# A two-layer hybrid trunk on eight cores: the first layer's input-projection weights loaded once for both position parts of the first half

### Which function is being tuned?

```python
def even_mixer(h, w_in, conv_w, conv_b, w_r, b_r, w_i, b_i, lam, sc_conv_w, w_out):
    z = h @ w_in                                  # 1024 -> 5 x 512
    xa, ga, bg, cg, hs = jnp.split(z, [...], axis=-1)
    xa = causal_dwconv(xa, conv_w) + conv_b
    ya = rg_lru(xa, w_r, b_r, w_i, b_i, lam) * jax.nn.gelu(ga)
    yb = bg * causal_dwconv(cg * hs, sc_conv_w)
    return jnp.concatenate([ya, yb], axis=-1) @ w_out

for layer in range(DEPTH):
    hn = rms_norm(h, norm_mix_pre[layer])
    m = even_mixer(hn, ...) if layer == 0 else odd_mixer(hn, ...)
    h = h + rms_norm(m, norm_mix_post[layer])
    f = swiglu(rms_norm(h, norm_ffn_pre[layer]), ...)
    h = h + rms_norm(f, norm_ffn_post[layer])
```

### What does the change do?

A unit's index is now kept by half and channel group instead of in one variable that is renewed whenever the order changes group. In the first half, the second part (t = 1) finds the unit of t = 0 and uses it; no second unit is made, so four lru and four sc loads disappear (20 cells' worth), and the first four of each kind stay in the ring until t = 1 has read them. The planner places all later units anew. In the second half the same loads are made as before.

```diff
     def even_units(self, half, order, line, at_once=1):
-        groups = [[Step(half=half, j=j, t=t, opens=i == 0 or order[i - 1][0] != j) for i, (j, t) in enumerate(order)
-                   if i // at_once == g] for g in range(len(order) // at_once)]
+        groups = [[Step(half=half, j=j, t=t) for j, t in order[at_once * g:at_once * (g + 1)]]
+                  for g in range(len(order) // at_once)]
...
     def lru_xa(self, s):
-        if s.opens:
-            self.lru_unit = self.unit(("lru", s.j), KC * 256)
-        s["unit"] = self.lru_unit
+        if (s.half, s.j) not in self.lru_units:
+            self.lru_units[(s.half, s.j)] = self.unit(("lru", s.j), KC * 256)
+        s["unit"] = self.lru_units[(s.half, s.j)]
...
     def sc_cg(self, s):
-        if s.opens:
-            self.sc_unit = self.unit(("sc", s.j), KC * 384)
-        s["scu"] = self.sc_unit
+        if (s.half, s.j) not in self.sc_units:
+            self.sc_units[(s.half, s.j)] = self.unit(("sc", s.j), KC * 384)
+        s["scu"] = self.sc_units[(s.half, s.j)]
```

More of the change, by code:

```diff
@@ L111, in __init__ @@
         self.units = []
+        self.lru_units = {}
+        self.sc_units = {}
         self.offset = []
```

### Where does the old version spend its time?

How to read it: one execution, slowest core, us unless ns; L and a number is a source line. 1 busy time by engine, 2 the same in 40 slices (tenths; PEclk the granted TensorE clock), 3 DMA queues, 4 the chain that set the end, 5 groups by cost and what they waited for, 6 DMA issues and landing times.

```text
span 1386.2 us, 18759 instructions; the slowest of 8 cores (1377.0 to 1386.2 us)
## 1 busy us (share of the span) xinstructions
PE 1315.9 (95%) x6448; PEld 605.1 (44%) x6448; DVE 598.2 (43%) x842; ACT 512.3 (37%) x766; POOL 217.4 (16%) x492
## 2 busy tenths in 40 slices
PE   3977899999999999999999999999999999999997
PEld 2433444444444444444444444444444444444443
DVE  4877655666554345432354344432354222111122
ACT  4656863777843323222133323222133201111110
POOL 3112211100122112011022112011022002000000
PEclk9998999999999999999999999999999999999999
DMA  9999949654589329935558428935458439953042
GB/s 210 194 170 204 205 120 183 111 100 64 91 214 202 115 106 162 166 68 92 99 141 206 133 104 155 161 69 92 92 152 194 125 106 166 173 89 60 8 114 92
DMA packets 50925, 183.89 MB, mean 133 GB/s; under 512 B 5904, under 2 KB 6032, under 8 KB 50576
## 3 DMA queue, kind: packets, MB, share of 16 engines
q0 software_dynamic: 28368, 102.38, 45.3%
q1 hardware_dynamic: 22320, 80.26, 17.4%
q10 hardware_dynamic: 144, 0.05, 0.0%
HBM read 251.48 MB, written 33.55 MB: 206 GB/s over the span
## 4 chain that ended last, share of the span: by engine, by line
PE 85%; DVE 4%; issue 3%; DMA 3%; ACT 3%; POOL 1%; DVEq 0%; POOLq 0%; ACTq 0%; SPq 0%
PE psum L850 41%; PE psum L915 22%; PE psum L859 11%; PE psum L903 7%; DMA wring<-w_sc 2%; PE psum L883 2%; PE psum L925 2%; DMA WORK<-x 1%; DVE WORKB L1097 1%; DVE psum L1083 1%; POOL STAT L1249 1%; DVE A L1122 0%; POOL wring L1271 0%; DVE WORK L1087 0%; PE psum L893 0%
## 5 line engine op out<-in xcount | busy, mean ns | idle before, releaser
L850 PE MATMUL psum<-XN,wring 128*128 128x512 bf16 x2816 | 638.4, 380 | 8.9 <-DVE A L1103 5.2
L850 PEld LDWEIGHTS psum<-XN,wring 128*128 128x128 bf16 x2816 | 274.5, 98 | 337.6 <-issue 16.8
L915 PE MATMUL psum<-wring,A 128*128 128x512 bf16 x1408 | 307.3, 379 | 0.0
L1103 DVE TENSOR_TENSOR A<-A,psum 128x512 bf16<-128x512 bf16 x176 | 120.2, 685 | 296.0 <-PE psum L850 286.1
L859 PE MATMUL psum<-XN,wring 128*128 128x512 bf16 x896 | 220.3, 394 | 8.5 <-DMA wring<-w_sc 4.5
L963 ACT ACTIVATE A<-psum 128x512 bf16<-128x512 f32 x176 | 105.0, 597 | 324.5 <-PE psum L850 324.2
L1083 DVE SCALAR_TENSOR_TENSOR psum<-psum,STAT,GAIN 128x1024 f32<-128x1024 f32 x64 | 82.7, 1292 | 299.1 <-POOL STAT L1249 299.1
L915 PEld LDWEIGHTS psum<-wring,A 128*128 128x128 bf16 x1408 | 137.1, 98 | 162.1
L944 ACT ACTIVATE WORKB<-psum 128x1024 bf16<-128x1024 f32 x64 | 65.5, 1023 | 334.7 <-PE psum L915 253.8
L859 PEld LDWEIGHTS psum<-XN,wring 128*128 128x128 bf16 x896 | 88.1, 101 | 119.3 <-issue 25.2
L903 PE MATMUL psum<-wring,Y 128*128 128x512 bf16 x512 | 119.7, 388 | 10.7 <-DVE Y L1150 8.4
(11 more groups left out here) (116 smaller groups left out, 613.6 us busy)
## 6 DMA issues: line engine op xcount, KB each, us to landing
wring<-w_gu POOLq DMA_DIRECT2D x88, 512.0 KB, 16.3
hbuf<-WORK SPq DMA_DIRECT2D x48, 512.0 KB, 3.5
WORK<-hbuf SPq DMA_DIRECT2D x48, 512.0 KB, 5.2
wring<-w_dn POOLq DMA_DIRECT2D x44, 512.0 KB, 7.1
WORK<-x SPq DMA_DIRECT2D x32, 512.0 KB, 8.9
wring<-w_outs POOLq DMA_DIRECT2D x20, 512.0 KB, 7.1
wring<-w_sc POOLq DMA_DIRECT2D x12, 768.0 KB, 23.8
out<-WORK SPq DMA_DIRECT2D x16, 512.0 KB, 3.1
```

Of the source, the lines that this page charges most:

```text
L850: ins = e.matmul(ps(s.bank), lhsT=W[:, c, s.up * P:(s.up + 1) * P], rhs=XN[s.half][:, c, toks(s.tile)], start=(c == 0), stop=(c == KC - 1))
L915: ins = e.matmul(ps(it.pair + q), lhsT=A[:, c, blk(it.b)], rhs=W[:, c % 2, q * NT:(q + 1) * NT], start=(c == 0), stop=(c == HC - 1))
L1103: e.tensor_tensor(out=a, in0=a, in1=ps(s.bank), op=ALU.mult).then_inc(sems["up"], 1)
```

### How fast was the old version?

| | |
|---|---|
| time, median of 3 runs | 1384.99 us (1384.36 to 1386.15) |
| the profiled execution | 1387.77 us |
| its span on the slowest core (core 4) | 1386.2 us |
| spans of the eight cores | 1377.0 to 1386.2 us |
| TensorE matmul busy | 1315.9 us, 95% of the span |
| VectorE, ScalarE, GpSimd busy | 598.2, 512.3, 217.4 us |
| moved by DMA | 183.89 MB, mean 133 GB/s |

### Faster or slower?

New time over old: 1.0015, so close to no change.

The changed kernel takes 1387.21 us (median of 20 runs) against 1385.35 us for the kernel before in as many: ratio 1.0015, 95% interval 1.0008 to 1.0022. That is 2 us slower, inside the 0.2% band but clear of noise, and on the other side of the forecast of 1383.5 us.

The account below looks back on a forecast made before the run. VectorE, nearly full beside full DMA engines, was taken to bound the first 200 us; of some 30 us of removed DMA only 0 to 4 us, perhaps 1 to 2, would show, giving 1383.5 us, range 1378.5 to 1388.

Parts of the forecast that it names:

- the 0.2% band: Whole kernel: time within 0.2% of before, chance 0.54; faster by over 0.2% had 0.30.
- the ring is as full as before in the second part: Weight ring, first half's second part: 20 cells of lru and sc, 8 of output projection, 4 left.
- the last of the eleven gate-and-up loads: First layer's feed-forward: issued at 182.93 us, it still waits for the last reader of the mixer's weights.
- The rival: Late gate-and-up unit: cells free one mixer group later, landing exposed about 5 us, time 1390 us; slower by over 0.2%: 0.16.
- slower by over 0.2%: Whole kernel: outcome band given chance 0.16; its strongest way was the new placement in the ring, 1390 us.
- What the waits said: First 200 us: TensorE waits mostly for VectorE, 21.2 us, only 4.5 us for weights; ScalarE's x waits 2.7 us.
- The gain of the dropped loads: First 200 us: 0 to 4 us expected, perhaps 1 to 2 us of the 2.7 + 4.5 us DMA waits.

### Why was the prediction wrong in its direction?

**The main cause.** The planner puts each weight unit on neighbouring cells of a ring of 32 cells, and GpSimd issues the unit's load when the last reader of what lay there is done. The change dropped eight loads but broke the free room of this ring into single cells, and so delayed one load that was near the path. The eleventh gate-and-up load of the first layer's feed-forward was issued at 206.6 us instead of 182.9 us, in front of the first sc load (the 3-cell weight unit) of the second half's mixer. TensorE then waited up to 1.2 us for this unit or up to 3.1 us for the sc unit behind it, where no core had waited over 0.2 us, and on four of eight cores the granted clock fell to its lower level for a few microseconds. Delaying this one load in the kernel before, with nothing dropped, made it 0.16% slower (1386.4 against 1384.2 us); the change itself made it 0.15% slower. With the dropped loads kept dropped and only eight units laid in other cells (the 3-cell units in pairs), so that the load went at 182.9 us again, the kernel took 1381.2 us, 0.22% less than before.

**What does not add up.** The delay alone cost 2.2 us in the kernel before, but the change as it is and the same change with its first units laid otherwise differ by 5.9 us. The traced executions show a part of the difference. From 206 to 236 us the two kernels with the late load lost about the same, 2.7 and 2.9 us on the mean of eight cores. But the kernel that only delays the load also won, against the kernel before, 0.7 us near 390 us and 0.9 us near 1145 us. There, four of eight cores of the kernel before have a mean clock of 0.89 from 1140 to 1155 us and take 1.7 us longer than the other four (72.9 against 71.2 us from the 701st to the 721st ScalarE instruction); every core of every other traced kernel has 1.00. Each of these is one execution, and why the late load should take these losses away is not shown.

**The step that failed** is the statement that the ring is as full as before in the second part, and that the last of the eleven gate-and-up loads, issued at 182.9 us, still waits for the last reader of the mixer's weights. In its place it waited for the output projection, and went at 206.6 us. The cells were counted, 20 of the mixer's units, 8 of the output projection and 4 free, but not whether two free ones touch. A unit of three cells that is replaced by one of two leaves a single cell; four single cells (6, 11, 16 and 19) were left by the plan at the moment when the eleventh unit needed a pair. In the kernel before the second-part units lay over freed ones in another pattern, and the eleventh unit still found a pair.

**The rival was named, with the right trigger, and a size that came near partly by luck.** The prediction's strongest way to a slower kernel was a late gate-and-up unit whose cells come free one mixer group later, so that its landing is exposed for about 5 us and the time is 1390 us. The stretch from 206 to 236 us grew by 3.6 to 5.3 us on the four cores that lost the clock, and the difference between the change as it is and the one with its 3-cell units laid in pairs was 5.9 us; the time was 1387.2 us because the change also gains. But no single wait was over 3.1 us in the traced execution of the changed kernel, and about 1.7 us of the growth is the lower clock, which the rival did not name. The place was off too: the late unit itself was waited for on four cores, by 0.2 to 1.2 us, and on seven cores, and longest, the sc unit behind it in the queue. The chance was guessed: 0.16 went to slower by over 0.2%, though the planner's rule for cells, which decides the delay, could have been followed for the eleven loads. That the time fell into the likeliest band, within 0.2%, is luck: a loss and a gain, the one left out of the forecast and the other put too low, nearly cancel.

**What the waits said, held.** The prediction said that DMA engines with less to do bring little in the first 200 us, since VectorE is nearly as full there. The first half of this is what the trace shows: from 80 to 90 us the DMA share fell from 1.04 to 0.31, and TensorE did 5.57 us of work in place of 5.00 on the slowest cores (3.6 to 5.9 us over the eight cores before, 3.6 to 6.6 now). All that comes before 206 us is worth at most 1 us: ScalarE's 185th instruction, near 206 us, comes 1.0 us earlier on the mean of eight cores, but it comes 1.2 us earlier too in the kernel that dropped nothing and only issued one load later, so it cannot be told from the spread between executions. That VectorE is what sets the pace was not tested.

**The gain of the dropped loads was about 3 us, not 1 to 2.** With the late load put right, the kernel that drops the loads took 3.0 us less than before; the prediction sought the gain in waits of the first 200 us. One part of it stands elsewhere: near 390 us VectorE waited for a block of x in the kernel before, 0.8 to 3.9 us on its eight cores, 0.3 to 1.7 us in the changed kernel, and 0 to 1.6 us with the first units laid in pairs (six cores with a mean clock of 0.99). The stretch around it took 46.8 us before, 45.3 us in both kernels that drop the loads, and 46.1 us in the one that keeps them and delays one. Later loads stand in another order there; that this order is the cause was only argued. Another part stands near 1145 us, where four cores of the kernel before lost 1.7 us each at the lower clock and no core of the others did; but that loss was gone too where no load was dropped, so it is not shown to be a gain of the dropped loads. Where the rest of the 3 us lies stays open.

**On the queue and the clock.** From issue to landing the first sc load of the second half took 12.2 us in the kernel before, 14.2 us in the changed kernel, 13.9 us with the one load delayed and 11.4 us with its units in pairs (means of eight cores). The first two differ by 2.0 us, near the 2.4 us that 512 KB need at the 215 GB/s of the stretch (an estimate). The Trainium skill says in "DMA: Bandwidth & Descriptors", section "Two DMAs through the same engine are not ordered", that within one queue of one engine descriptors start in order. That a load issued first thus takes its time from the one behind it is worked out from this, and the trace agrees. The rest of the delay is the issue: as third of its batch the sc load went 1.3 us later against the work around it, so that it landed 3.4 us later in all. The Trainium skill's page "TensorE: Matmul & The Clock Gate", section "HAM oscillation — how this bites in real kernels", describes a wait for DMA after which the next matmuls run at the lower clock; the traces agree on four of eight cores (on one of them two groups of matmuls took 2.38 and 3.13 us in place of 1.89), and on another that waited 2.1 us the clock stayed at 1.00. The length of the wait alone does not decide it: with only the one load delayed, a core that waited 2.0 us fell to the lower clock and one that waited 3.0 us did not.

### What carries over to other kernels?

In a ring of cells with units of different sizes, room is not the number of free cells but the runs of neighbouring ones: keeping units longer changes which neighbours come free together, so follow the placement of the next ten loads, not only the sum. A load that is dropped early can delay one that is due much later; look in the new trace for the issue time of every load that stood near its use. Lay units of the odd size side by side, so that what they free can be filled without remainders.

### What did the runs show that was not expected?

A landing that comes about 3.4 us later (mean of eight cores) cost 3.6 to 5.3 us on half of the cores: the wait, and then a few microseconds at the lower clock, where two groups of eight matmuls took 1.7 us more. Since the time is that of the slowest of eight cores, it pays nearly the full price in every execution, though the other four cores paid 0 to 2 us in the traced one: over 19 executions of the changed kernel the cores' spans have two heaps, near 1376 and near 1384 us.
